# Hybrid pooling/mLSTM block on 8 cores: v one step ahead, two convolutions of the first head inside its own backward pass, and all q/k products of heads three and four in the backward pass ahead of theirs

## The diff under test

All 20 items of heads three and four go into the backward pass of the head before (`AHEAD = 0`, one table of 20 places), and none is left in a forward pass of the first two heads. In a backward pass the v product of the next step is issued ahead of the items and the state product of this one; v alternates between two banks and the state product uses one bank instead of two. The last two convolutions of the first head of each sequence are items of its own backward pass (`OWN`), at its first two steps. The first sequence's tokens are taken in from the last tile to the first, so that its q/k items run in the order of the backward pass. With these go the order of some DMA issues and waits, and the step at which VectorE writes the second head's diagonals.

```diff
-    order_x = q4(0) + q4(1) + conv(0) + q4(2) + conv(1) + q4(3) + conv(2) + conv(3)
+    order_x = q4(3) + q4(2) + conv(3) + q4(1) + conv(2) + q4(0) + conv(1) + conv(0)
...
-    BACK_ALL = (0, 1, 2, 3, 3, 4, 4, 5, 6, 6, 7, 7, 8, 9, 9, 10, 10, 11, 12, 14)
-    BACK = (0, 1, 2, 3, 4, 6, 6, 7, 8, 9, 11, 14)
-    AHEAD = 2 * NG
+    BACK_ALL = (1, 2, 2, 3, 3, 4, 4, 5, 6, 6, 7, 7, 8, 9, 9, 10, 10, 11, 12, 14)
+    BACK = (0, 1, 2, 3, 3, 4, 4, 5, 6, 6, 7, 7, 8, 9, 9, 10, 10, 11, 12, 14)
+    AHEAD = 0
+    OWN = NI - 2
...
     def order_of(H):
-        return order_x if H == 0 else (order_o, order_b, order_f, order_f)[H % NH]
+        return order_x if H == 0 else (order_o, order_b, order_b, order_b)[H % NH]
...
     def ahead_items(P, t):
-        return [t // 2] if P % NH < NH - 2 and t % 2 == 1 else []
+        return [t // 2] if P % NH < NH - 2 and t % 2 == 1 and t // 2 < AHEAD else []
...
-                 "end": (ps_nb, ps_nc, ps_b, ps_na), "back": (ps_u0, ps_u1, ps_nb, ps_nc), "ahead": (ps_u0, ps_u1)}
+                 "own": (ps_u0, ps_u1, ps_nb, ps_nc), "back": (ps_u0, ps_u1, ps_nb, ps_nc), "ahead": (ps_u0, ps_u1)}
...
-        ps_bw = (ps_p, ps_s)
+        ps_bw = (ps_p, ps_p)
+        ps_vb = (ps_s, ps_b)
...
             def first():
                 e.wait_ge(a_xt, NT // 2)
                 e.wait_ge(v_xt, NT // 2)
-                for k in range(K0, NI):
+                for k in range(K0, OWN):
                     item(0, k)
...
+            def v_tile(sq, h, i):
+                t = NT - 1 - i
+                n = n_b(sq, h, False, i)
+                e.wait_ge(a_b, n - 1 if i > 0 else n)
+                if i == 0:
+                    e.wait_ge(v_sp, 2 * NT * (sq * NH + h))
+                mm(ps_vb[i % 2][:, 0:256], [(xT[:, c, t * 128:(t + 1) * 128], wv[:, c, 0:256]) for c in range(8)]).then_inc(p_b, 1)
...
                     if h > 0:
-                        n = n_b(sq, h, False, i)
                         if i == 0:
                             e.wait_ge(wv_ld, 16 * (H + 1))
-                        e.wait_ge(a_b, n)
-                        mm(ps_b[:, 0:256], [(xT[:, c, tc_], wv[:, c, 0:256]) for c in range(8)]).then_inc(p_b, 1)
+                            v_tile(sq, h, 0)
+                        if i + 1 < NT:
+                            v_tile(sq, h, i + 1)
                     elif sq == 0:
                         fold(i)
+                    if h == 0 and i < NI - OWN:
+                        item(H, OWN + i)
                     if i == 0 and h == 0:
-                        e.wait_ge(a_un, head_out(H))
+                        e.wait_ge(a_un, early_out(H))
...
                         e.wait_ge(v_ks, n + 1)
-                        e.wait_ge(v_pp, n - 1 if i > 0 else n)
+                        e.wait_ge(v_pp, n)
...
-                    if i == 1 and h + 1 < NH:
+                    if i == (3 if h == 0 else 1) and h + 1 < NH:
                         diagonals(H + 1)
```

More of the change, by code:

```diff
@@ L125, in build, with tok @@
     order_f = q4(3) + q4(2) + q4(1)[:2] + conv(3) + q4(1)[2:] + conv(2) + q4(0) + conv(1) + conv(0)
-    BACK_ALL = (0, 1, 2, 3, 3, 4, 4, 5, 6, 6, 7, 7, 8, 9, 9, 10, 10, 11, 12, 14)
-    BACK = (0, 1, 2, 3, 4, 6, 6, 7, 8, 9, 11, 14)
-    AHEAD = 2 * NG
-    LOAD_AT = ((10, 11), (8, 9), (9,))
+    BACK_ALL = (1, 2, 2, 3, 3, 4, 4, 5, 6, 6, 7, 7, 8, 9, 9, 10, 10, 11, 12, 14)
+    BACK = (0, 1, 2, 3, 3, 4, 4, 5, 6, 6, 7, 7, 8, 9, 9, 10, 10, 11, 12, 14)
+    AHEAD = 0
+    OWN = NI - 2
+    LOAD_AT = ((10, 11), (10, 11), (11,))
     U_AHEAD, U_BACK = 8, 14
     U_FWD = (4, 5, 6, 7, 9, 10, 11, 12, 14, 15)
-    UNDER = {4: 1, 5: 1, 6: 1, 7: 1, 8: 1, 9: 1, 10: 1, 11: 1, 12: 2, 13: 1, 14: 1, 15: 2}
+    UNDER = {4: 1, 5: 1, 6: 1, 7: 1, 8: 1, 9: 1, 10: 1, 11: 1, 12: 2, 13: 1, 14: 1, 15: 1}
     K0 = sum(UNDER.values())
     V0_AT = {t: [0, 1, 2] if t == 3 else [t - 1] for t in range(3, NT)}
+    def tok(t):
+        return slice((NT - 1 - t) * 128, (NT - t) * 128)
     def order_of(H):
-        return order_x if H == 0 else (order_o, order_b, order_f, order_f)[H % NH]
+        return order_x if H == 0 else (order_o, order_b, order_b, order_b)[H % NH]
     def item_of(H, k):
@@ L167, in build @@
     V_AT = {0: 3, 1: 3, 2: 4, 3: 4, 4: 5, 5: 5, 6: 5, 7: 6, 8: 6, 9: 7, 10: 7, 11: 7, 12: 8, 13: 8, 14: 9, 15: 9}
-    U_AT = {3: 1, 4: 1, 5: 1, 6: 2, 7: 1, 8: 1, 9: 1, 10: 2, 11: 2, 12: 2, 13: 2, 14: 1, 15: 2, 16: 1}
+    U_AT = {3: 1, 4: 1, 5: 1, 6: 2, 7: 1, 8: 1, 9: 1, 10: 2, 11: 2, 12: 2, 13: 2, 14: 1, 15: 1}
     G_AT = 9
@@ L333, in build @@
         RINGS = {"begin": (ps_u0, ps_u1, ps_na, ps_nb), "out": (ps_u0, ps_u1), "late": (ps_u0, ps_u1, ps_s, ps_p),
-                 "end": (ps_nb, ps_nc, ps_b, ps_na), "back": (ps_u0, ps_u1, ps_nb, ps_nc), "ahead": (ps_u0, ps_u1)}
+                 "own": (ps_u0, ps_u1, ps_nb, ps_nc), "back": (ps_u0, ps_u1, ps_nb, ps_nc), "ahead": (ps_u0, ps_u1)}
         out_slots = [t for t in sorted(U_AT) for _ in range(U_AT[t])]
         def stage_of(H, k):
+            if H % NH == 0 and k >= OWN:
+                return "own"
             if H == 0:
@@ L340, in stage_of @@
             if H % NH == 0:
-                return "end" if out_slots[k] == NT else "out" if item_of(H, k)[0] == "Q" else "late"
+                return "out" if item_of(H, k)[0] == "Q" else "late"
             return "ahead" if H % NH > 1 and k < AHEAD else "back"
@@ L348, in lane_places @@
             c = item_of(H, k)[0] == "C"
+            if H % NH == 0 and k >= OWN:
+                return [("b", H, k - OWN)] * 4
             if H == 0 and k >= K0:
@@ L356, in lane_places @@
                 t, sq = out_slots[k], H // NH - 1
-                late = ("o", sq, t if out_slots[min(k + 1, NI - 1)] == t else t + 1)
+                late = ("o", sq, t if out_slots[min(k + 1, OWN - 1)] == t else t + 1)
                 return [("o", sq, t)] * 2 + [late] * 2 if c else [("o", sq, t)]
@@ L368, in build @@
                     lane_lists.setdefault(at_, []).append((H, k, lane))
-        lane_order = [("x", 0, t) for t in range(NT)] + [("first", 0, k) for k in range(K0, NI)]
+        lane_order = [("x", 0, t) for t in range(NT)] + [("first", 0, k) for k in range(K0, OWN)]
         for sq in range(NSEQ):
@@ L380, in unit_out, with early_out @@
             return item_out(H, order_of(H).index(u))
+        def early_out(H):
+            return max(item_out(H, k) for k in range(OWN))
         def head_out(H):
@@ L463, in load_x @@
                     e.wait_ge(v_xn, t - 7)
-                e.dma_start(out=xin_at(t), in_=x_d[sq, t * 128:(t + 1) * 128, :]).then_inc(x_ld[t % 8], 16)
+                e.dma_start(out=xin_at(t), in_=x_d[sq, tok(t)]).then_inc(x_ld[t % 8], 16)
             def load_res(sq, t):
@@ L521, in _ @@
                 if sq == 0:
-                    for g in range(NG):
+                    for g in range(NG - 1, -1, -1):
                         k_tokens(0, g)
@@ L551, in _ @@
                         e.wait_ge(p_o, 2 * (sq + 1) * NT)
-                        for g in range(NG - 1, -1, -1):
+                        for g in (3, 2):
                             k_tokens((sq + 1) * NH, g)
                     y_store(sq, t)
+                    if more and t == NT - 1:
+                        for g in (1, 0):
+                            k_tokens((sq + 1) * NH, g)
                     if t + 4 < NT:
@@ L598, in v0_tile @@
                     e.wait_ge(v_v0, n - 1)
-                mm(ps_v0[t % 2][:, 0:272], [(xT[:, c, t * 128:(t + 1) * 128], wv[:, c, :]) for c in range(8)]).then_inc(p_v0, 1)
+                rows = tok(t) if sq == 0 else slice(t * 128, (t + 1) * 128)
+                mm(ps_v0[t % 2][:, 0:272], [(xT[:, c, rows], wv[:, c, :]) for c in range(8)]).then_inc(p_v0, 1)
             def item(H, k):
@@ L609, in item @@
                     e.wait_ge(v_gg, H // NH + 1)
-                if stage_of(H, k) == "end":
+                if stage_of(H, k) == "own" and H > 0:
                     e.wait_ge(v_yo, 2 * (H // NH) * NT)
@@ L618, in item @@
                     if H == 0:
-                        e.wait_ge(a_xt, 2 * (g + 1))
-                        e.wait_ge(v_xt, 2 * (g + 1))
+                        e.wait_ge(a_xt, 2 * (NG - g))
+                        e.wait_ge(v_xt, 2 * (NG - g))
                     elif H % NH == 0:
@@ L683, in fold @@
                     e.wait_ge(fo_ld, 32)
-                    e.wait_ge(a_un, head_out(0))
                 if i >= 1:
@@ L694, in pass1 @@
                     t = NT - 1 - i
-                    tc_ = slice(t * 128, (t + 1) * 128)
                     if i == NT - 1:
                         e.wait_ge(a_un, head_out(H))
+                        if h > 0:
+                            e.wait_ge(a_b, n_b(sq, h, False, NT - 2) + 1)
                         scores(H, 0)
                     if h > 0:
-                        n = n_b(sq, h, False, i)
                         if i == 0:
                             e.wait_ge(wv_ld, 16 * (H + 1))
```

(28 more changed lines are left out.)

## The computation

```python
qk = silu(centred_depthwise_conv(concat([q, k]), conv_qk_w, conv_qk_b))   # width 5
# per head and direction, chunkwise with running-max stabiliser m
kw = kc * exp(w_end - m_chunk)
c_chunk = einsum('bhcld,bhcle->bhcde', kw, vc)        # state added by a chunk
# scan over chunks: c_new = keep * c_st + add * c_add
num_inter = einsum('bhld,bhde->bhle', q_blk, c_st)
...
scores = einsum('bhcld,bhcsd->bhcls', qc, kc) * d
num = einsum('bhcls,bhcsd->bhcld', scores, vc) + inter_scale[..., None] * num_inter
den = sum(scores) + inter_scale * den_inter
h = num / maximum(abs(den), exp(-m_t))[..., None]
...
hb = h_fwd + h_bwd          # then RMSNorm per head, sigmoid(o) * silu(z_b)
...
out = x + rms_norm(merged @ w_out, norm_post_g)
```

## The kernel as it stood

| what | value |
|---|---|
| time, median of 3 (lowest to highest) | 1717.03 us (1715.23 to 1720.49) |
| the profiled execution's own time | 1721.09 us |
| its span on the slowest core | 1718.5 us (cores 1702.5 to 1718.5) |
| TensorE busy | 1615.8 us (94%) |
| VectorE, ScalarE, GpSimd busy | 802.1, 669.7, 439.4 us |
| TensorE share of the chain that ended last | 89% |
| mean granted TensorE clock, by core | 0.984 to 0.989 |
| waits of TensorE for ScalarE's copy of v | 10.6 us in 16 waits (one bank), 4.6 us in 8 (the other) |

### One profiled run, no edit

The page is one execution under the profiler, slowest core; times in us unless marked ns, Lnnn a source line. Parts: engine busy times, 40 slices in busy tenths (PEclk is TensorE's granted clock), DMA queues, the critical chain, the costliest instruction groups (busy, mean ns, idle before and its releaser), DMA issues.

```text
span 1718.5 us, 36601 instructions; the slowest of 8 cores (1702.5 to 1718.5 us)
## 1 busy us (share of the span) xinstructions
PE 1615.8 (94%) x11634; PEld 866.5 (50%) x11634; DVE 802.1 (47%) x2080; ACT 669.7 (39%) x1525; POOL 439.4 (26%) x714
## 2 busy tenths in 40 slices
PE   4978999999999999999997899998999999999998
PEld 3545565555555444444453455555565554444443
DVE  4334747567474322222443366574756642111137
ACT  4655444444343233333344344444443421112123
POOL 2112232333231123232111223233232211222222
PEclk9989999999999999999998989999999999999999
DMA  9643141223121633433866123223130241212157
GB/s 248 125 75 70 37 69 32 48 51 61 40 37 27 111 80 83 102 85 88 241 206 137 36 33 58 46 38 60 38 73 3 42 84 23 49 25 49 25 142 275
DMA packets 121160, 135.41 MB, mean 79 GB/s; under 512 B 91152, under 2 KB 99728, under 8 KB 116752
## 3 DMA queue, kind: packets, MB, share of 16 engines
q1 hardware_dynamic: 111472, 79.86, 17.3%
q0 software_dynamic: 9504, 53.22, 17.2%
HBM read 142.22 MB, written 23.07 MB: 96 GB/s over the span
## 4 chain that ended last, share of the span: by engine, by line
PE 89%; issue 3%; ACT 3%; DMA 2%; DVE 2%; DVEq 0%; SPq 0%; ACTq 0%; POOL 0%; POOLq 0%
PE ps_u L568 28%; PE ps_b L568 26%; PE ps_n L568 15%; PE ps_p L568 8%; PE ps_s L568 7%; PE ps_u L637 2%; ACT qkt L919 1%; DMA xin<-x 1%; PE ps_n L637 1%; DMA xT<-x_ch 1%; ACT vtok L1006 1%; PE ps_n L834 1%; DVE sp L1279 1%; ACT tgs L919 0%; DVE cst L1254 0%
## 5 line engine op out<-in xcount | busy, mean ns | idle before, releaser
L568 PE MATMUL ps_b<-wog,xT 128*128 128x512 bf16 x1024 | 243.4, 380 | 3.4 <-ACT tgs L919 3.2
L568 PE MATMUL ps_u<-xT,wqk 128*128 128x512 bf16 x704 | 170.4, 387 | 13.4 <-ACT qkt L919 13.3
L1254 DVE SCALAR_TENSOR_TENSOR cst<-cst,gx,ps_p 128x512 f32<-128x512 f32 x168 | 124.8, 743 | 117.2 <-PE ps_p L568 117.2
L1557 POOL TENSOR_TENSOR mgT<-tA,tB 128x512 bf16<-128x512 f32 x64 | 80.8, 1263 | 346.3 <-DVE tB L1376 346.3
L1492 POOL TENSOR_SCALAR cbb<-cst,gx 128x512 bf16<-128x512 f32 x120 | 88.6, 739 | 264.2 <-DVE cst L1254 221.4
L1515 POOL TENSOR_SCALAR cbf<-cst,gx 128x512 bf16<-128x512 f32 x120 | 83.3, 694 | 284.1 <-DVE cst L1254 277.9
L568 PEld LDWEIGHTS ps_b<-wog,xT 128*128 128x128 bf16 x1024 | 93.2, 98 | 102.4 <-issue 8.5
L919 ACT ACTIVATE tgs<-ps_b 128x256 f32<-128x256 f32 x256 | 84.4, 381 | 130.2 <-PE ps_b L568 78.4
L568 PEld LDWEIGHTS ps_u<-xT,wqk 128*128 128x128 bf16 x704 | 69.2, 99 | 86.2 <-issue 21.5
L919 ACT ACTIVATE tmp<-ps_n,rr 128x256 f32<-128x256 f32 x128 | 60.7, 474 | 119.2 <-DVE rr L1333 119.1
L568 PE MATMUL ps_b<-wv,xT 128*128 128x256 bf16 x768 | 100.1, 273 | 2.2 <-issue 2.2
(11 more groups left out here) (276 smaller groups left out, 3046.5 us busy)
## 6 DMA issues: line engine op xcount, KB each, us to landing
xin<-x SPq DMA_DIRECT2D x32, 512.0 KB, 7.3
w<-w POOLq DMA_DIRECT2D x16, 1024.0 KB, 9.4
ybT<-x SPq DMA_DIRECT2D x32, 512.0 KB, 6.2
wog<-w_og POOLq DMA_DIRECT2D x8, 1024.0 KB, 9.8
y<-yo SPq DMA_DIRECT2D x16, 512.0 KB, 4.4
y<-ybT SPq DMA_DIRECT2D x15, 512.0 KB, 3.8
wv<-w_v POOLq DMA_DIRECT2D x8, 544.0 KB, 5.4
wqk<-w_k POOLq DMA_DIRECT2D x8, 512.0 KB, 7.5
```

What stands on the lines that cost most here:

```text
L568: ins = e.matmul(out, l, r, start=(i == 0), stop=(i == n - 1))
L1254: e.scalar_tensor_tensor(cst32[:, n % 2, :, :], cst32[:, (n - 1) % 2, :, :], gxs(GK, 0 if fwd else 1, H % NH, i), src, ALU.mult, ALU.add). ...
L1557: e.tensor_tensor(mgT[:, oc, g * 512:(g + 1) * 512], tA[:, k, :], tB[:, k, :], ALU.add).then_inc(g_mg, 1)
```

## A guess before measuring

The prediction took TensorE, busy 94% of the span, to bound the kernel, but VectorE's 3.53 us round the forward passes without products. About 42 us lost against about 35 us gained summed to +7 us: 1724 us, between 1707 and 1740 us.

## On the chip

Slower: a run takes 2.4% more time than it did.

The changed kernel takes 1755.58 us in the median of three runs (1754.5 to 1761.62), the one before 1717.03 us (1715.23 to 1720.49). The ratio is 1.024, 95% interval [1.0221, 1.026]: slower by 38 to 45 us. The profiled execution's slowest core spans 1752.9 us.

What follows compares the result with a forecast made beforehand.

Steps and rivals of the forecast that it cites:

- The forward passes: Forward passes of the first two heads: without products, from about 59.8 us to 56.5, perhaps 55; 4 to 5 us saved each.
- The backward passes: Backward passes of the second and third head: each takes on 8 products of 1.89 us, 15.1 us more.
- the 35 us on the other side: Gains set against the 42 us loss: v copy waits, convolution waits, sequence start and boundary; together about 35 us.
- v ahead, 15 us given: v product issued a step ahead: takes away TensorE's waits for the v copy, 10.6 us and 4.6 us in the other bank.
- a state product in one bank should cost nothing: State product in one bank instead of two: a whole step for VectorE's 0.74 us, so no cost.
- The convolution waits, 5 us given: Fuller backward passes: they hide some convolution waits, about 5 us.
- The start, 7 to 8 us given: Kernel start, 12 us with 6.4 us idle at clock 0.72 behind two convolutions: 7 to 8 us of idle time and clock regained.
- The boundary, 7 to 8 us given: Boundary of the sequences, 120 us with 18.7 us idle at clock 0.90: 7 to 8 us of idle time and clock regained.

## Review

### Why the prediction was right on the direction and too small in size

The prediction was 1724 us, with 1707 to 1740 as its range; the change was slower, as forecast, but at 1755.58 us (1754.5 to 1761.62) outside the range. The kernel before took 1717.03 us.

**The main cause: forecast as a whole, with two terms too large.** The change is slower because it takes 32 products of 1.89 us out of forward passes that can't get faster than VectorE's round of 3.52 us a step, and puts them into backward passes that are bound by TensorE. With these products moved alone, the kernel took 1753.34 us against 1715.32 (ratio 1.0216 [1.0196, 1.0236]); with them put back into the changed kernel, 1715.3 us (0.9996). With seven eighths of the products' matmuls left out and put nowhere, 53 us of TensorE work, the kernel still took 1701.85 us against 1715.32, 11 to 19 us less.

The forecast was 4 to 5 us saved in a forward pass and 15.1 us added to a backward one, 42 us in all; measured were 40.7 us on core 0 and 40.3 us in the mean of the cores, over the eight passes that gave products away or took them in. That the sum came so close is in part luck, as both terms were too large and their errors took each other away. With these products moved alone, a forward pass of core 0 saved 3.0 us and a backward pass gained 12.2 us.

- *The forward passes.* The forecast took two steps of 7.47 us, called all of it TensorE's work, and halved what a product left over. But in the kernel before, the steps stand mostly at 3.53 and 3.76 us in turn, 7.29 us a pair: one of them is VectorE's round already, and the product makes the other some 0.24 us longer. The pair of 7.47 us was longer than most.
- *The backward passes.* The forecast charged them with the products in full and also counted, as a gain of v ahead, the waits for ScalarE's copy of v in them. The products fill part of these waits by themselves: with the products moved alone they fell from 15.2 to 8.2 us. That is 1.8 us for each of the four passes, out of the 2.9 us by which the term was too large; the rest was not followed up.

**The step that failed: the 35 us on the other side.** The prediction set against the loss 15 us for the waits on the v copy, 5 us for convolution waits, and 7 to 8 us of idle time and regained clock each at the start and at the boundary of the sequences. The kernel with all those parts of the change and the products where they were ran at 0.9996 [0.9978, 1.0013] of the one before, and the changed kernel is no faster than the one with the products moved alone. So these terms were worth at most 4 us together, where 35 us were given. One by one, as the traces show them:

- *v ahead, 15 us given.* Alone it took 1718.56 us against 1715.32 (ratio 1.0011 [0.9999, 1.0022]). TensorE's waits for the v copy fell only from 15.2 to 7.2 us, and its waits for VectorE's state update rose from 3.7 to 11.9 us. The prediction said that a state product in one bank should cost nothing, since it had a whole step of time. It has that in steps that carry an item; but in the backward pass that was looked at, the waits that v ahead was to remove were all in steps that don't, and there 0.58 us of waiting for the v copy became 0.34 us for the bank. At the border of the passes the wait grew from 0.80 to 1.33 us.
- *The convolution waits, 5 us given.* With the products moved alone, in the fuller backward passes, TensorE waited 31.2 us for the convolutions' evictions on core 0, and 30.2 us before. Nothing was hidden.
- *The start, 7 to 8 us given.* Here some 3 to 5 us came. From the span's start to the first head's forward pass the eight cores took 149.7 us in the mean before (145.9 to 153.4) and 144.9 us after (141.9 to 148.4); it was 146.6 us with everything but the products, 150.3 us with the products moved alone and 149.6 us with v ahead alone. The convolutions at the end did move out of the way, and with them most of the waits for their evictions (10.8 us became 4.2 us, from 78 to 150 us on core 0). But the gates' chain of small operations came out from behind them: TensorE waited 3.9 us for it in the changed kernel. On core 0 this left nothing, 148.41 us after and 148.56 us before.
- *The boundary, 7 to 8 us given.* The convolution waits gave way to one of 6.8 us for the DMA that turns the k tokens (7.3 us with everything but the products, 0.4 us with the products moved alone): the first head's backward pass now comes soon after the convolutions that make these tokens. TensorE's waits around the boundary sum to 21.9 us after and 21.2 us before on core 0, and the clock in 120 us there was 0.92 against 0.90. From the start of the first sequence's last forward pass to the second sequence's first forward pass the cores took 532.7 us after and 530.9 us before in the mean.

That the own convolutions and the reversed order give a little at the start and nothing at the boundary is read from the traces and from the run with everything but the products; they were not run by themselves.

In the mean of the eight cores the span grew by 38.5 us: 40.3 us in the eight passes, 4.8 us less at the start, 1.8 us more at the boundary, and 1.2 us more in all the rest.

### What to carry to other kernels

Before work is moved out of a stage, the stage's next limit has to be found: here the bare steps in the same trace stood at VectorE's 3.52 us round, right below the 3.76 us of the steps that carried a product, so that taking out 1.89 us of work gave back about 0.24 us. A wait that is named in the profile isn't a gain until what stands right behind it has been looked up, in the very steps where the wait occurs: the bank's reader behind the v copy, the gates behind the convolutions, a DMA behind the last eviction. Nor may it be counted once as a gain and once more as room that moved work will fill. Filler belongs where the feeding engine has time to spare, which is in the passes bound by the other engine's round.

### What the runs showed of the hardware

- In VectorE's round in the changed kernel, instructions that use each other's result start 0.26 us apart although each takes 0.15 to 0.17 us (starts at 279.66, 279.92 and 280.18 us on core 0). With a detour over ScalarE's 0.47 us eviction 1.1 us pass from the reciprocal's start to the sum's (280.18 to 281.28). In this round VectorE is at its limit at 80% occupancy (40.18 of 50 us).
- TensorE's named waits are less than what it loses: from 152 to 203 us, nearly all of the first head's forward pass in the changed kernel, its matmuls leave 7.0 of 51 us idle, of which 4.9 us are put down as waits and 3.2 us, in 10 places, as the one for VectorE's state. The distance of the rounds is the surer reading.
- Beside VectorE's round most of a product is hidden: 1.89 us of TensorE work in every second step of a forward pass made that step 3.76 instead of 3.53 us long.
